# Scan stage: where the next tile of attention outputs is loaded, rounded and subtracted

**Trace summary.** The page is one execution under the profiler, slowest core; times in us unless marked ns, Lnnn a source line. Parts: engine busy times, 40 slices in busy tenths (PEclk is TensorE's granted clock), DMA queues, the critical chain, the costliest instruction groups (busy, mean ns, idle before and its releaser), DMA issues. The chain is left out here.

```text
span 2881.0 us, 43636 instructions
## 1 busy us (share of the span) xinstructions
PE 2673.0 (93%) x16598; PEld 2359.5 (82%) x16598; DVE 1228.4 (43%) x3366; ACT 887.1 (31%) x1933; POOL 865.6 (30%) x663
## 2 busy tenths in 40 slices
PE   6999999999999999997899999999935999976999
PEld 6899999999998888885799999999824777865675
DVE  3345454444000015442565666656515555533321
ACT  3312221222111111211255555555615444422000
POOL 1055454512121213121023333333431333331510
PEclk9999999999999999999899999999967999987999
DMA  4233345565223111112544554545244666536841
GB/s 158 85 91 103 104 131 154 149 206 161 79 75 126 59 58 58 69 49 77 161 136 120 170 163 134 165 119 171 74 110 155 198 176 197 176 120 205 317 181 66
DMA packets 197789, 382.26 MB, mean 133 GB/s; under 512 B 61612, under 2 KB 119188, under 8 KB 183733
## 3 DMA queue, kind: packets, MB, share of 16 engines
q1 hardware_dynamic: 156916, 229.77, 26.6%
q0 software_dynamic: 38016, 145.28, 15.3%
q10 hardware_dynamic: 2672, 4.74, 0.5%
HBM read 259.94 MB, written 125.15 MB: 134 GB/s over the span
## 5 line engine op out<-in xcount | busy, mean ns | idle before, releaser
L118 PE MATMUL bank<-w_hi,hT_hi 128*128 128x256 f32 x1792 | 506.9, 283 | 5.4 <-POOLq L426 2.8
L120 PE MATMUL bank<-w_hi,hT_lo 128*128 128x256 f32 x1792 | 503.9, 281 | 0.0
L119 PE MATMUL bank<-w_lo,hT_hi 128*128 128x256 f32 x1792 | 502.3, 280 | 0.0
L1180 PE MATMUL front<-k_hi,q_st 128*128 128x256 f32 x768 | 316.7, 420 | 29.7 <-DMA k_lo<-qk 23.0
L118 PEld LDWEIGHTS bank<-w_hi,hT_hi 128*128 128x128 f32 x1792 | 337.7, 188 | 6.2 <-POOLq L426 3.1
L120 PEld LDWEIGHTS bank<-w_hi,hT_lo 128*128 128x128 f32 x1792 | 338.2, 189 | 0.0
L119 PEld LDWEIGHTS bank<-w_lo,hT_hi 128*128 128x128 f32 x1792 | 337.6, 188 | 0.0
L1223 PE MATMUL obank<-turned_p,v_in 128*128 128x128 f32 (+1 forms) x1632 | 315.3, 326 | 4.6 <-ACT turned_p L1356 3.5
L1343 ACT ACTIVATE score<-score,ntop_sb 128x256 f32<-128x256 f32 (+1 forms) x768 | 289.8, 454 | 5.3 <-DMA ntop_t<-ntop 4.7
L1223 PEld LDWEIGHTS obank<-turned_p,v_in 128*128 128x128 f32 x1632 | 266.9, 194 | 21.7 <-ACT turned_p L1356 4.9
L1181 PE MATMUL front<-k_lo,q_st 128*128 128x256 f32 x768 | 274.4, 365 | 0.0
(11 more groups left out here) (299 smaller groups left out, 4951.1 us busy)
## 6 DMA issues: line engine op xcount, KB each, us to landing
qk<-xc_in SPq DMA_DIRECT2D x64, 512.0 KB, 5.0
w_raw<-w_in POOLq DMA_DIRECT2D x26, 1024.0 KB, 7.6
q_st<-qk POOLq DMA_DIRECT2D x16, 1024.0 KB, 5.3
k_hi<-qk POOLq DMA_DIRECT2D x16, 1024.0 KB, 7.5
k_lo<-qk POOLq DMA_DIRECT2D x16, 1024.0 KB, 9.5
v_in<-v_out POOLq DMA_DIRECT2D x16, 1024.0 KB, 9.7
cum_all<-cum SPq DMA_DIRECT2D x16, 1024.0 KB, 10.7
xcT<-xc SPq DMA_DIRECT2D x12, 1024.0 KB, 3.9
```

Source lines behind the costliest of these rows:

```text
L118: pe.matmul(out, lhs_hi(k), rhs_hi(k), start=k == 0, stop=False)
L119: pe.matmul(out, lhs_hi(k), rhs_lo(k), start=False, stop=False)
L120: last = pe.matmul(out, lhs_lo(k), rhs_hi(k), start=False, stop=k == KT - 1)
L1180: pe.matmul(out, lhs, with_axes(k_hi[:, b, 0:1], axes, first), start=True, stop=False)
```

**Old kernel.**

- time, median of 3 runs: 2878.9 us (2875.65 to 2883.46)
- profiled execution: time: 2882.66 us
- profiled execution: span: 2881.0 us
- TensorE matmul busy: 2673.0 us, 93% of the span
- VectorE busy: 1228.4 us, 43%
- ScalarE busy: 887.1 us, 31%
- GpSimd busy: 865.6 us, 30%
- mean granted TensorE clock: 0.968

**Computes.**

```python
# SSD over 16 chunks of 128 tokens, 16 heads of 64, state of 128 (2 groups)
a_cs = cumsum(dt * a)                       # within a chunk
lmat = exp(where(causal, a_cs[l] - a_cs[s], -inf))
y_diag = (C B^T * lmat) @ (x * dt)
states = B^T @ (exp(a_cs[-1] - a_cs) * x * dt)
h = h * exp(a_cs[-1]) + states              # carried from chunk to chunk
y = y_diag + exp(a_cs) * (C @ h_prev) + d_skip * x
s = rmsnorm(y * silu(z)) * ssd_norm_w
a = attention_output * silu(g)              # computed in the stage before
out = x + concat([a, s]) @ w_out
```

**Change tried.** On ScalarE the rounding of tile c+1 moves from the head of round c to behind the preparation of chunk c+1. On VectorE its subtraction moves from behind the exponents to behind the weighing, ahead of `apply(c)`, which updates the state. On GpSimd the load of tile c+2 moves from the end of round c to its head. No instruction is added or removed.

```diff
@@ -1577,12 +1577,11 @@
 
             prepare(0)
             for c in range(NC):
-                if c + 1 < NC:
-                    high(c + 1)
                 if c >= 1:
                     square(c - 1)
                 if c + 1 < NC:
                     prepare(c + 1)
+                    high(c + 1)
                 if c >= 1:
                     take_out(c - 1)
             square(NC - 1)
@@ -1636,6 +1635,8 @@
 
             prepare(0)
             for c in range(NC):
+                if c + 2 < NC:
+                    load_m(c + 2)
                 if c >= 1:
                     gate(c - 1)
                     root(c - 1)
@@ -1644,8 +1645,6 @@
                     prepare(c + 1)
                     load_x(2 * c + 2)
                     load_x(2 * c + 3)
-                if c + 2 < NC:
-                    load_m(c + 2)
             gate(NC - 1)
             root(NC - 1)
 
@@ -1765,7 +1764,6 @@
                     take_a(2 * c - 1)
                 if c + 1 < NC:
                     exponents(c + 1)
-                    low(c + 1)
                 if c >= 1:
                     mean(c - 1)
                     norm(c - 1)
@@ -1774,6 +1772,7 @@
                 take_a(2 * c)
                 if c + 1 < NC:
                     weigh(c + 1)
+                    low(c + 1)
                 apply(c)
             take_a(2 * NC - 1)
             mean(NC - 1)
```

**After the run.** Change in run time: -0.73%.

The changed kernel takes 2857.55 us (median of 4 runs, 2855.35 to 2861.44), the kernel before 2877.56 us (4 runs, 2875.65 to 2883.46): 20.0 us less, a ratio of 0.9927 with a 95% interval of 0.9906 to 0.9949.

The account below looks back on a forecast made before the run. The scan was taken as bound by TensorE, with one hole: its wait for ScalarE's copy, late behind a tile's transfer. 2878.9 minus 15 gave about 2864 us, range 2858 to 2874.

Parts of the forecast that it names:

- TensorE's one hole in a round: In the scan, the state product (L1828) waited for ScalarE's copy of the turned chunk: 15.1 us, in 8 of 16 rounds.
- 4 to 5 us were forecast: On ScalarE, the copy begins earlier by the wait of 4.05 us and the rounding of 1.05 us.
- the whole prize: In the scan, all 15.1 us of TensorE's waits for the copy come off the time of 2878.9 us.
- 0 to 3 us of losses: In the scan, a few late transfers cost 0 to 3 us; no new stall of TensorE was expected.
- The subtraction in front of the state's update: On VectorE, 1.23 us now stands between weighing and update, against 2.13 us of slack before the next transposes into that bank.
- The way to a slower kernel: Late cumulative sums set the weighing; 1.23 us falls on the state's chain in some 15 rounds: 18 us, 2897 us; slower: 0.06.

**Why the prediction was wrong: the right mechanism, and a wait priced at its idle time alone.**

**What bound the scan: right.** The forecast was that TensorE's one hole in a round was its wait for ScalarE's copy of the turned chunk, that the copy was late because ScalarE first waited for the next tile's transfer, and that the earlier load and the later rounding together take the transfer off that path. With the change the wait is gone, and the rounds between the first and the last take 22.14 or 22.15 us where they took 22.25 to 25.87. In the round of the longest stall before, ScalarE had stood idle 8.08 us for the tile ahead of its rounding, and TensorE then 3.45 us for the copy behind it. In a round of the changed kernel the copy begins 2.16 us behind the start of the transposes that it copies, in one of before 7.27 us: 5.1 us earlier, where 4 to 5 us were forecast. With the load alone issued earlier the kernel took 2859.89 us, with rounding and subtraction alone set later 2859.28 us, beside 2890.88 us of the kernel before in the same series: each part alone brings the whole gain. So the main cause of the faster kernel is that the transfer no longer stands ahead of the copy, and neither the rounding's own 1.05 us nor the load's place as such.

**The size: the step that failed.** The forecast took the 15.1 us that the waits show as the whole prize (2878.9 minus 15) and set 0 to 3 us of losses against it. That term was too small: it prices a wait at its idle time and leaves out what the wait does to the clock behind it. The medians differ by 20.0 us. In the two profiled executions the 15 rounds, from the first to the last start of the state product (one in each round), took 355.44 us before and 331.27 us after: 24.2 us. Their sum is:

| | us |
|---|---|
| shown as waits for the copy (8 waits, 0.59 to 3.45) | 15.1 |
| lower clock behind the four waits of 2.50 to 3.45 us (1.79 + 1.73 + 1.74 + 1.80) | 7.1 |
| the rest: 1.6 in the eight rounds with a wait (some 0.2 each, beyond what is shown as idle), 0.4 in the others | 2.0 |

The last two terms were left out. They are 9.1 us, more than the distance from the forecast's 15 us to the 20.0 us between the medians: the execution from which the waits were read was among the slower ones of its kernel, so its 15.1 us may be more than the waits of a median one, and that the forecast missed its range by only half a microsecond is in part luck. The main cause of the gain being larger than forecast is the clock: behind a long wait TensorE worked at 1.2 GHz for a while, so that the round that began with it, and had no wait of its own, was 1.7 to 1.8 us too long. This was tested by putting waits into the changed kernel. A wait shown as 1.14 us in each round made the round 1.34 us longer at a granted clock of 1.00; one shown as 3.29 us made twelve rounds 5.16 us longer each and two rounds 6.2 and 6.3 us longer, with the clock at 0.93 over the rounds. The trace of before, at hand when the forecast was made, held both signs: a state product of 2.81 us behind the longest wait, where 1.88 is usual, and a granted clock of 0.68 from 2302 to 2306 us, right behind that product's start at 2300.13.

**The losses: none.** The subtraction in front of the state's update was feared a little. The update now ends 4.07 us ahead of the transposes into its bank (2.13 us before), since ScalarE's exponentials start 4.8 us earlier (3.8 us behind the start of the transposes, 8.6 us before) while the subtraction takes 1.2 and the weighings, which now overlap a product on GpSimd, 1.7 more: 1.9 us are gained. The way to a slower kernel, 2897 us by late cumulative sums, did not come: TensorE waits for the update in no round of the changed kernel.

**What stays open.** The medians lie 20.0 us apart, the rounds of the two profiled executions 24.2 us, the spans 27.3 us (of the 3.1 us between these, 1.4 lie ahead of the scan's loop, in work that the change leaves as it was). And in the later series of runs the kernel before took 2890.88 us, 13 us more than at first, while the two kernels without the wait took 2859 to 2860 us, some 2 us more than the changed kernel's 2857.55. That fits waits whose length hangs on when the transfers land in an execution, and so do the mean clocks of the runs in it (0.965 to 0.968 for the kernel before, 0.968 to 0.971 for the two without the wait), but no trace of the kernel before was taken in that series, so this is argued and not shown.

**What to carry to other kernels.**

A wait of TensorE can be worth more than its idle time. Look at the round behind it: compare the starts of one operation from round to round, and where a round without a wait is too long, look at the granted clock of its first microseconds; here the waits of 2.50 to 3.45 us cost 1.7 to 2.8 us on top, those of 0.59 to 1.37 us at most 0.3, and none in between was measured. And where an engine's round begins with a step that waits for a transfer, everything behind it in the round waits too: move either the step back or the load forward; here one of the two was enough.

**What was not expected of the hardware.**

- The price of a wait of TensorE grows faster than its length: 1.34 us for 1.14 us shown as idle, 5.16 us for 3.29 us shown as idle. What comes on top of the long waits is 1.73 to 1.80 us for the four of the kernel before and 1.67 us in twelve like rounds with a wait put in, but 2.74 and 2.80 us in two other rounds with the same wait put in, where the clock stayed at 1.2 GHz for longer.
- GpSimd's product of 128x1024 that scales the chunk for the state (`xend`) took 1.90 us at the median before and 2.51 us after, and up to 2.99 us. After, it starts when TensorE's state product is done, which falls close to the start of VectorE's weighing; in one round both began at 2340.02, and the two weighings took 4.07 us together, where a round of before shows 2.36:

```profile
2340.02 4.07 DVE L1734 TENSOR_TENSOR cum_all<-cum_all,masked 128x1024 f32<-128x1024 f32 x2 [1.10 <-ACT cum_all L1570]
2340.02 2.99 POOL L1614 TENSOR_TENSOR xend<-xdt,fac 128x1024 f32<-128x1024 f32 x1 [4.25 <-PE XA L1827]
```

  Before, the two overlapped in no round, and `xend` took 1.90 or 1.91 us in all of them. After, the weighings grow in every round in which the two overlap, and `xend` only where it does not begin first (in one round it began at 2362.17, 0.20 us ahead, and took 1.91 while the weighings took 3.92). In the round shown `xend` gained 1.09 us, nearly one of the two weighings (1.2), and the weighings gained 1.71, nearly one `xend`: as if they took turns, which no run tested by itself. It cost nothing here: TensorE needs both only in the next round, some 17 us later, and waits for neither.
